# A six-layer transformer kernel: narrow columns packed with values, and a new order of steps in its two sparse-attention layers

## The diff under test

1. In A layers the last 256 value columns are taken out of the tail and put beside the 72 narrow columns: two tiles (`beside`, 328 columns, half the depth each) replace the narrow tile, and one tile (`queries`, 256 columns, full depth) replaces the tail's two. VectorE copies out the 72 columns (`evac_ki`), then ScalarE the 256.
2. `memory()` takes layers in pairs (1, 2) and (3, 0): a tile holds the keys of both, or the values of both. The values' matmuls have 512 moving columns.
3. Layer 0: the angles stand right behind the first chunk of `project(0)`, and the `high` and `low` of three tiles move behind its third and fourth chunk (`hooks`). The packed columns stand where the narrow ones stood.
4. Layer 3: the indexer's statistics, rope, norm and transpositions of row block 0 (`indexer_rows`) start behind that block's packed columns; block 1's follow (`indexer_rest`).
5. A layers: the values' product of block 0 comes in front of `qm`. The units start one chunk earlier, the first memory unit moves behind the first unit of block 1, and two transpositions for `w_out` are issued right behind unit steps instead of behind a chunk.
6. Products wait for the transposed rows that they read alone (`row_turns`).

Layers of kinds B and C keep their order and their tiles.

```diff
-BOTH = ("turned", "memory", "tail")
+BOTH = ("turned", "memory", "tail", "queries")
+BESIDE = MEMW + IDX_H + HD
+PAIRS = ((1, 2), (3, 0))
...
+                hooks[2 * half + rb]() if hooks else self.on()
...
+        self.first_memory_tile = len(self.tiles)
+        for pair in PAIRS:
+            for part, sort in (("keys", "memory"), ("values", "block")):
+                uses = [self.gemms.take() for _ in range(2)]
+                for half in range(2):
+                    t = self.tile("w_mem_kv", pair, part, "pair", 4 * half)
+                    for n in range(2):
+                        self.gemm(t, n, half, ("mem",), "gemm", uses[n], sort)
+                        if half:
+                            self.evacuate((part, pair))(n, uses[n], t)
+                        if t == self.first_memory_tile and not n:
+                            self.memory_rows(1)()
+                        else:
+                            self.on()
+            for layer in pair:
+                if layer:
+                    self.add("park", layer)
...
+    def indexer_rows(self, layer, rb):
+        self.add("ki_stats", (layer, rb))
+        self.add("rope", ("qi", layer, rb))
+        yield
+        self.add("ki_norm", (layer, rb))
+        yield
+        self.turn("qi", layer, rb, range(4), "act")
+        yield
+        self.turn("ki", layer, rb, range(1), "act")
+    def dots(self, layer, rb):
+        per = 8 // (rb + 1)
+        for g in range(0, IDX_H, per):
+            heads = tuple(range(g, g + per))
+            self.add("dots", Dots(layer, rb, heads, self.wide.take(), self.take_prob(("dots", layer, rb, g))))
+            yield
+    def top_scores(self, layer):
+        for n in range(TOPK // 8):
+            self.add("top8", (layer, n))
+            if n % 2 if n < 6 else n < TOPK // 8 - 1:
+                yield
+        self.add("choose", layer)
+    def indexer_rest(self, layer):
+        yield from self.indexer_rows(layer, 1)
+        for rb in range(RB):
+            yield from self.dots(layer, rb)
+        yield from self.top_scores(layer)
...
+        def beside_out(rb, use, t):
+            self.blocks[("v", layer), rb] = use
+            self.add("evac_ki", (layer, rb, use, t))
+        def beside(hooks):
+            uses = [self.gemms.take() for _ in range(RB)]
+            for half in range(2):
+                t = self.tile(w_in, at, None, "beside", 4 * half)
+                for rb in range(RB):
+                    self.gemm(t, rb, half, gen, "gemm", uses[rb], "beside")
+                    if half:
+                        beside_out(rb, uses[rb], t)
+                    hooks[half][rb]()
...
+            t = [self.tile(w_in, at, None, "beside", 4 * half) for half in range(2)]
+            t_more = self.tile(*more[:4], 0)
...
+                self.gemm(t[0], rb, 0, gen, "gemm", use_ki, "beside", prompt=True)
+                self.split()
+                self.gemm(t[1], rb, 1, gen, "gemm", use_ki, "beside", prompt=True)
+                beside_out(rb, use_ki, t[1])
                 if rb == 0:
                     late()
+                    self.beside(self.indexer_rows(layer, 0))
                 else:
-                    self.beside(self.indexer_work(layer))
+                    self.drain()
+                    self.beside(self.indexer_rest(layer))
                 self.on()
...
+            def tables():
+                self.low()
+                self.add("rope_tables")
+            def two():
+                self.split()
+                self.ahead()
             self.block(w_in, at, 3 * MIX, gen, qi[-1])
-            project(0)
-            self.add("rope_tables")
+            self.block(*proj(0)[:3], gen, proj(0)[-1], hooks=[tables, self.low, self.split, two])
             self.add("small")
             self.beside(self.memory_norm())
             project(1)
             self.drain()
-            narrow([self.memory_rows(0), self.on])
...
-        ahead = 1 if kind == "B" else 0
-        units = self.headed(own[0] + own[1][:ahead] + mem[:1] + own[1][ahead:] + mem[1:], 1 - ahead)
+        ahead = 0 if kind == "C" else 1
+        units = self.headed(own[0] + own[1][:ahead] + mem[:1] + own[1][ahead:] + mem[1:], 0 if kind == "B" else 1)
...
+            t = [self.tile(*values[:4], 4 * half) for half in range(2)]
+            t_tail = [self.tile(tail[0], tail[1], None, "queries", 0)] * 2
+        else:
+            t_tail, t = [[self.tile(*what[:4], 4 * half) for half in range(2)] for what in (tail, values)]
...
+        some(0, t, ("proj", layer, 3), "block", [begin if kind == "A" else self.on, self.on])
+        if kind == "A":
+            some(0, t_tail, ("qm", layer), "queries", [self.on] * 2)
...
         def first_turned():
+            if kind == "A":
+                self.step_background()
             if kind != "B":
                 self.xt(mix, 0, (0,))
-            self.on()
...
+            if kind != "A":
+                assert len(self.units[layer, 0]) == len(own[0]) + 1
+                self.xt(mix, 0, (1,))
...
+            if KINDS[layer] == "A":
+                self.xt(mix, 0, (1,))
...
+            if KINDS[layer] != "A":
+                self.drain()
+        def rest():
...
+            bank, half = ring.place(j.use), j.half
+            w = {"beside": BESIDE, "queries": SEQ}.get(j.kind, BLK)
...
+    def evac_ki(j):
+        layer, rb, use, tile = j
+        act.wait_ge(*K.keys_out.at((layer, rb)))
+        e.activation(K.last_values(layer, rb), psum[:, K.gemms.place(use), 0:MEMW],
+                     ACT.Copy).then_inc(K.gemms.sem(use), 1)
...
+        for what, r in [("q", rb)] + [("k", r) for r in range(rb + 1)] if j.kind != "mem" else ():
+            for use in plan.row_turns[what, j.layer, r]:
+                pe.wait_ge(*K.tr.out(use))
...
+        for to, out in zip(K.evac_to(j.where, j.rb), K.evac_from(j)):
+            m = e.activation(to, out, ACT.Silu if j.silu else ACT.Copy, scale=K.evac_scale(j.where, j.rb))
+        m.then_inc(K.ring(j.ring).sem(j.use), 1)
...
+    def last_values(self, layer, rb):
+        if layer == 0:
+            return (self.zeros32, self.ret_s[1][:, 0:MEMW])[rb]
+        return self.proj[:, rb, 4 * BLK:3 * MIX]
...
+        elif what == "pair":
+            c0 = MEMW if cols == "values" else 0
+            own = np.concatenate([inputs[name][n][r, c0:c0 + MEMW] for n in layer], axis=1)
+        elif what == "beside":
             c0 = 3 * MIX + IDX_W
-            own = m[:, c0:c0 + IDX_H + HD]
+            own = np.concatenate([m[r, 4 * BLK:3 * MIX], m[r, c0:c0 + IDX_H + HD]], axis=1)
+        elif what == "queries":
```

More of the change, by code:

```diff
@@ L240, in ahead, with block @@
             self.high()
-    def block(self, name, layer, cols, gen, then, what="half", late=None):
+    def block(self, name, layer, cols, gen, then, what="half", late=None, hooks=None):
         uses = [self.gemms.take() for _ in range(RB)]
@@ L997, in place_left @@
     plan = K.plan
-    if where[:2] == ("proj", 0) and where[2] > 1 or where == ("tail", 0):
+    if where[:2] == ("proj", 0) and where[2] > 1:
         for layer in range(1, len(KINDS)):
             engine.wait_ge(*K.parked[layer].at(0))
-    if where == ("mem", 3):
+    if where[0] in ("keys", "values") and where[1] == PAIRS[1]:
         engine.wait_ge(*K.parked[1].at(0))
@@ new lines, in gemm @@
+            turned = j.kind in ("turned", "memory", "queries") or (j.kind, rb) == ("tail", 1)
+            for r in range(RB) if j.kind in BOTH else (rb,):
+                pe.wait_ge(*K.tr.out(plan.xt_uses[j.gen, r, half]))
+            for k in range(4) if j.part is None else range(2 * j.part, 2 * j.part + 2):
+                if j.tile < len(PIECES):
+                    pe.wait_ge(*K.taken.at((j.tile, k * PIECES[j.tile] // 4)))
+                kk = 4 * half + k
+                at = (kk if j.kind == "queries" else k) * w
+                first, last = kk == 0, kk == KC - 1
+                if j.kind in BOTH:
+                    for n in range(2):
+                        dst, c = psum[:, bank, n * SEQ:n * SEQ + SEQ], at + rb * SEQ
+                        cols = slice(c + n * P, c + n * P + P) if turned else slice(c, c + SEQ)
+                        rows = slice(None) if turned else slice(n * P, n * P + P)
+                        x_hi, x_lo, w_hi, w_lo = rows_hi[:, kk, rows], rows_lo[:, kk, rows], hi[:, cols], lo[:, cols]
+                        both = (w_hi, w_lo, x_hi, x_lo) if turned else (x_hi, x_lo, w_hi, w_lo)
+                        m = products(e, dst, *both, first and n == 0, last and n == 1)
+                else:
+                    left = [v[:, kk, rb * P:rb * P + P] for v in (rows_hi, rows_lo)]
+                    m = products(e, psum[:, bank, 0:w], left[0], left[1], hi[:, at:at + w], lo[:, at:at + w], first, last)
@@ L1183, in weigh @@
                     if c0 + w > 4 * BLK:
-                        pe.wait_ge(*K.made(("tail", j.layer), 0))
```

(16 more changed lines are left out.)

143 lines of the change are left out of this document (52 added, 91 removed).

## What the kernel has to compute

```python
mem_n = layer_norm(mem, mem_ln_g, mem_ln_b)
# kind A (layers 0 and 3):
q, k, v, qi, wi, ki, qm = split_cols(x @ w_in_a[j], (768, 768, 768, 512, 8, 64, 256))
q, k, qi = apply_rope(q), apply_rope(k), apply_rope(qi)       # angles from the positions
ki = apply_rope(layer_norm(ki, idx_kn_g[j], idx_kn_b[j]))
score = sum over 8 heads of relu(qi . ki) * wi                 # indexer; causal
sel = top_k(score, 64)                                         # per query
mix = softmax(q . k over sel) @ v                              # 12 heads of 64
# every kind:
mk, mv = split(mem_n @ w_mem_kv[i], 2)                         # 256 columns each
mo = memory_attention(qm, mk, mv)                              # 4 heads of 64
mixed = concatenate([mix, mo]) @ w_out[i]
```

## The kernel as it stood

| | us |
|---|---|
| median of 3 runs | 1611.76 (1610.82 to 1611.80) |
| the profiled execution | 1610.08 |
| its span, first to last instruction | 1608.30 |
| TensorE busy in it | 1577.9 (98%) |
| VectorE, ScalarE, POOL busy | 1073.3, 736.3, 48.9 |
| mean TensorE clock granted | 0.994 |

### One profiled run, no edit

The page is one execution under the profiler, slowest core; times in us unless marked ns, Lnnn a source line. Parts: engine busy times, 40 slices in busy tenths (PEclk is TensorE's granted clock), DMA queues, the critical chain, the costliest instruction groups (busy, mean ns, idle before and its releaser), DMA issues. The chain is left out here.

```text
span 1608.3 us, 20205 instructions
## 1 busy us (share of the span) xinstructions
PE 1577.9 (98%) x8390; PEld 1324.0 (82%) x8390; DVE 1073.3 (67%) x1405; ACT 736.3 (46%) x898; POOL 48.9 (3%) x89
## 2 busy tenths in 40 slices
PE   9999999999999999999999999999999999999998
PEld 6898888888878888888888888888888878887986
DVE  5784776756667767575766666766776667666755
ACT  5435444443444444344444443554444434564473
POOL 1100000000000000000000000000100000000000
PEclk9899999999999999999999999999999999999999
DMA  8552367564515666543367564422776546334530
GB/s 330 191 195 79 126 242 271 219 229 159 208 53 197 245 252 239 180 165 124 126 239 271 220 231 150 175 102 105 251 274 242 209 158 232 142 120 155 199 129 26
DMA packets 45323, 299.89 MB, mean 186 GB/s; under 512 B 5476, under 2 KB 5732, under 8 KB 11696
## 3 DMA queue, kind: packets, MB, share of 16 engines
q1 hardware_dynamic: 39024, 278.74, 46.9%
q0 software_dynamic: 5776, 19.01, 3.6%
q10 hardware_dynamic: 432, 0.85, 0.1%
HBM read 296.20 MB, written 2.65 MB: 186 GB/s over the span
## 5 line engine op out<-in xcount | busy, mean ns | idle before, releaser
L963 PE MATMUL psum<-w_high,xt_high 128*128 128x512 f32 (+2 forms) x1472 | 575.2, 391 | 8.5 <-DVE xt_low L1509 4.2
L1483 DVE TENSOR_TENSOR w_low<-w_raw,w_high 128x2048 fp32r<-128x2048 f32 (+1 forms) x240 | 544.4, 2271 | 43.7 <-ACT w_high L1294 42.3
L965 PE MATMUL psum<-w_high,xt_low 128*128 128x512 f32 (+2 forms) x1472 | 565.3, 384 | 0.0
L964 PE MATMUL psum<-w_low,xt_high 128*128 128x512 f32 (+2 forms) x1472 | 564.5, 383 | 0.0
L1294 ACT ACTIVATE w_high<-w_raw 128x2048 fp32r<-128x2048 f32 (+1 forms) x240 | 456.9, 1905 | 232.7 <-DMA w_raw<-in_weights 152.0
L963 PEld LDWEIGHTS psum<-w_high,xt_high 128*128 128x128 f32 x1472 | 278.3, 189 | 64.5 <-DVE w_low L1483 5.4
L965 PEld LDWEIGHTS psum<-w_high,xt_low 128*128 128x128 f32 x1472 | 278.0, 189 | 55.4
L964 PEld LDWEIGHTS psum<-w_low,xt_high 128*128 128x128 f32 x1472 | 278.7, 189 | 50.9
L1777 DVE TENSOR_TENSOR arena<-arena,psum 128x256 f32<-128x256 f32 x88 | 37.0, 420 | 207.0 <-ACT arena L1385 206.6
L963 PE MATMUL psum<-w_high,ht_high 128*128 128x512 f32 x352 | 140.8, 400 | 0.0
L965 PE MATMUL psum<-w_high,ht_low 128*128 128x512 f32 x352 | 137.5, 391 | 0.0
(11 more groups left out here) (233 smaller groups left out, 1613.2 us busy)
## 6 DMA issues: line engine op xcount, KB each, us to landing
w_raw<-in_weights SPq DMA_DIRECT2D x262, 1024.0 KB, 4.8
norm_params<-in_ln_g POOLq DMA_DIRECT2D x8, 512.0 KB, 4.3
norm_params<-in_ln_b POOLq DMA_DIRECT2D x8, 512.0 KB, 5.5
w_raw<-in_weights SPq DMA_DIRECT2D x4, 512.0 KB, 7.6
kv_outside<-arena POOLq DMA_DIRECT2D x3, 512.0 KB, 3.8
mem_kv<-kv_outside POOLq DMA_DIRECT2D x3, 512.0 KB, 3.7
norm_params<-mods_outside POOLq DMA_DIRECT2D x3, 512.0 KB, 6.0
x_rows<-in_x SPq DMA_DIRECT2D x2, 512.0 KB, 5.7
```

The lines of the kernel that those rows point to most:

```text
L963: e.matmul(dst, a_hi, b_hi, start=first, stop=False)
L964: e.matmul(dst, a_hi, b_lo, start=False, stop=False)
L965: return e.matmul(dst, a_lo, b_hi, start=False, stop=last)
L1483: e.tensor_tensor(K.w_lo[:, s, 0:w], K.w_raw[:, r, 0:w], K.w_hi[:, s, 0:w].bitcast(F32), ALU.subtract).then_inc(K.taken.hit(t), 1)
```

## Forecast, written ahead of the run

TensorE, busy 98% of the span, was taken as the bound. Terms -7.8 - 1.2 - 6.4 - 1.7 + 1.2 = -15.9 us from 1610.08 gave 1594.2, 1595.9 from the median; forecast 1595 us, range 1588 to 1603.

## Measured

The edit saved 0.72% of the run time.

The changed kernel takes 1599.2 us (median of 4 runs, 1599.08 to 1600.65) against 1611.8 for the kernel before (1610.82 to 1611.83): ratio 0.9928, 95% interval 0.9915 to 0.994. Measured a second time, it was 1598.3 against 1611.1, ratio 0.9923 (0.9909 to 0.9936). So 12.6 to 12.8 us are gained; the forecast's sum was 15.9.

What follows compares the result with a forecast made beforehand.

Steps and rivals of the forecast that it cites:

- part 3: First stage, layer 0: three TensorE waits and the low clock go (10.4 us), 4.0 return as new waits; net -6.4 us.
- part 4: Layer 3's indexer a block ahead: of rope waits of 1.07 and 1.57 us, 0.9 is left; -1.7 us.
- Part 1, packing: A layers: 96 matmuls of 72 and 256 columns become 48 of 328 at 150 ns per layer; -7.8 us in both.
- the lone formula: The Trainium skill's time for a lone matmul, adding 2.5 ns: 139 ns for 328 columns, 1.1 us more gained.
- Part 2, pairs: Memory's values in four layers: 192 matmuls of 256 columns become 96 of 512; -1.2 us, copies taken as 0.
- VectorE's walk: First stage: VectorE's steps added up by their own durations; lows end at 52.3, first memory product at 54.5 us.
- the first stage gains little: Rival, chance 0.25: VectorE's list runs late or new 2 us idles lower the clock; 1597 to 1600 us.
- Part 5, attention: A layers: two transpositions per layer directly behind a unit's start 0.3 us later; +1.2 us in the sum.
- Part 6: Narrower waits of products for transposed rows: these have been copied by then, so 0 us.
- VectorE keeps up: Rival, chance 0.13: in the first stage the 4.0 us of new waits stay away; 1591 us.
- The moved transpositions starve the products: Rival, chance 0.05: A layers' attention, a `low` behind them is needed at once, 13.8 us lost; 1609 us.
- packed columns cost as narrow ones did: Rival, chance 0.04: the 96 packed matmuls of the A layers take 508 ns each, +34 us; 1629 us.

Runs made afterwards that it cites:

- Kernel 1: The changed kernel with each packed matmul of 328 columns issued as one of 256 and one of 72; 1599.1 us.
- kernel 5: The changed kernel with the keys' rope put ahead of the same chunk's `top8` round on VectorE in layer 3; 1600.9 us.
- kernel 3: The changed kernel with layer 3's indexer work for both row blocks put back behind the second packed product; 1601.3 us.
- kernel 9: kernel 5 with the last round of `top8` and the choice of keys one step later, behind block 1's rope; 1597.4 us.
- kernel 4: The changed kernel with layer 0 reordered: `high` of tile 9 behind a copy, `low` of tiles 9 to 11 behind the memory's low halves; 1594.0 us.
- 8: kernel 4 with the `high` of tile 10 moved behind the memory rows' transpositions; 1593.9 us.
- 10: The changed kernel with the first-layer order of 8 and the layer 3 order of kernel 9 together; 1591.8 us.
- kernel 6: The changed kernel with the first-layer order of kernel 4 and the layer 3 order of kernel 5 together; 1597.4 us.

## Looking back

### Why the prediction was right, and where its sum was not

The time lies in the range, and the gain is four fifths of the forecast's. Two parts went otherwise than forecast: the clock did not stay up in the first stage (part 3), and the indexer's new order gained nothing against the kernel before (part 4).

- *Part 1, packing.* The spacing is 150 ns, as taken; at the spacings, the packed columns and the queries of layer 3 cost 7.2 + 5.7 us where the tail and the narrow columns cost 11.5 + 5.4, so 3.9 us go, as forecast. Kernel 1 shows that in the changed kernel layer 0's share is not worth its 3.9 us: undone, it fills waits. The forecast had these waits as a term of their own (part 3), so its sum held; the two terms can't be told apart as it did. The 13 ns by which the prediction sets its rows off from the lone formula are the distance of 256 and 512 columns to columns divided by 2.4 GHz; to the formula it is 10 to 11. The 72 columns lie 81.5 ns above columns divided by 2.4 GHz, which is what the packing saves.
- *Part 2, pairs.* The spacings give 1.2 us. Against it stands a wait of 0.55 us for a copy of one bank (the 0.6 in the first line of the groups above); forecast 0 with a bound of 2.7.
- *Part 3, first stage.* The three waits went. VectorE's walk was right up to the lows, done at 52.4 (52.3 forecast), and so were the first memory product, at 55.0 (54.5), and the new waits, 3.8 us (4.0), at the two places named. (TensorE alone, at 50.5 there, sums to 50.6.) In the last step there is some luck: the two copies took 0.3 us where 0.9 was taken, and ScalarE's high halves did not lie beside the last lows but behind them, which cost VectorE a wait of 0.94. Wrong was that the clock stays up behind the waits. It stayed up behind 2.4 us in kernel 5, and fell behind 2.6 in the changed kernel and in kernel 3, behind 2.4 in kernel 9, and in the second measurement behind the other wait (1.83 us, 0.72 in 45 to 51 us), where the slower products ran into the next wait and shortened it to 0.94. Where it fell behind the memory's wait, the stage from there was 1.3 to 1.5 us longer (135.1 to 135.3 against 133.7 to 133.8). So the rival "the first stage gains little" is in part what happened, at the price it named (1.6). That both measurements lie in its 1597 to 1600 is partly luck, since part 4 fell short too.
- *Part 4, the indexer ahead.* This step failed. It took the waits of before as what the move works on, 1.7 of 2.64; with the rest of the change in place the move had 4.6 us to work on (kernel 3) and left 2.69, or 2.20 in the second measurement. The order is worth 2.2 to 2.7 us (kernel 3), but against the kernel before nothing is left of it. What was left was in good part one of order on VectorE, not of its load: in kernel 9 the wait of 1.44 for rope is gone, with the same work.
- *Part 5, attention.* The moved transpositions start 0.3 us later behind a unit's than a chunk does, as forecast; the new wait of 0.4 us per layer was not in it. From the keys to the end of layer 0's mixer it is 5.0 us less (87.09 before, 82.11 after; 4.5 forecast to `w_out`). In layer 3, from the first transposition of the keys, it is 5.6 less (81.19 and 75.58), 0.7 of it waits for rope and copies at the keys.
- *Part 6.* Nothing in the trace speaks of these waits; they were not tried by themselves, nor were pairs and the order of the units.

In sums, by the second measurement's profile, which is 13.65 us below that of before: layer 0 10.6 of the 10.9 forecast, layer 3 3.2 of 5.0, all else 0.1 longer. The first measurement's profile is 4.2 us worse, most of it where the clock fell: 1.6 in layer 0, 0.5 in layer 3 and 2.1 in code that was not changed. There the stretch between the two A layers and the one behind layer 3 were each 1.1 to 1.2 us longer than before the change, and 0.1 less and 0.2 more in the second. So of the signs that the prediction named against itself, the falling clock came both times, and the change of over 1 us elsewhere once. Its two waits in layer 3 did not come under 1 us together either (1.44 and 0.47).

The other rivals: *VectorE keeps up* did not happen by itself, but kernels 4, 8 and 10 came near it or made it so by order, 4 to 7 us below the changed kernel. *The moved transpositions starve the products* and *packed columns cost as narrow ones did* (508 ns forecast, 150 measured) did not happen.

### What to carry to other kernels

Matmuls that were saved are worth their time less the waits that they filled: look first at what TensorE will wait for when they are gone, and count the two as one term. When an engine in a chain is busy without a gap, its order can still be wrong: put ahead what the next engine needs next, and ask of each step how long its result lies unused. Moving one step ahead of another moves the wait to the other, unless that has slack of its own: in kernel 5 layer 3 grew by 1.1 to 1.6 us, in kernel 9 it shrank by 0.6 to 1.0.

### What the runs showed of the hardware

A matmul of 328 columns in a row of its like takes 150 ns, on the line between 119.5 for 256 and 227 for 512. Split in two, the three matmuls of one product become six, which take 0.69 us instead of 0.45 (starts at 1003.45, 1004.13 and 1004.82 in kernel 1), unevenly: the first of the narrow three is followed after 0.03 us, the first of the wide three after 0.20.

Whether, and for how long, a wait of TensorE of 1.8 to 3.2 us is followed by the half clock differs between executions of the same stretch of code. 2.2 us gave 1.00 in kernel 5 and 0.66 in kernel 6. In the 8 us around the second block's 3.2 us, counted as above, the clock was 0.79 to 0.81 in eleven of the fourteen profiles, 0.67 and 0.66 in two (the first of the changed kernel, and kernel 4) and 1.00 in kernel 6. So a wait can cost itself and another 1 to 3 us, in a way that nothing read here foretells. It need not: in kernel 6 TensorE came to its next wait there sooner, and that took 2.03 us instead of 1.07. Most of the 4.2 us between the changed kernel's two profiles lies where the clock fell.
